# Weight slabs requested as two halves, with the requests of the dense layers paced by landings

### What does this kernel compute?

```python
for i in range(DEPTH):                                   # 2 layers, D_MODEL 1024, SEQ 512, float32
    mod = (silu(c) @ ada_w[i] + ada_b[i])[:, None, :]    # ada_w[i]: 1024 x 6144
    sh1, sc1, g1, sh2, sc2, g2 = jnp.split(mod, 6, axis=-1)
    h = modulate(rms_norm(x, norm_mix_g[i]), sh1, sc1)
    y = dilated_mixture_mixer(h, w_qkv, w_o, pos) if i == 0 else short_conv_mixer(h, w_in, conv_w, w_out)
    x = x + g1 * y
    h = modulate(rms_norm(x, norm_ffn_g[i]), sh2, sc2)
    x = x + g2 * swiglu_ffn(h, ffn_w_in[i], ffn_w_out[i])   # 1024 -> 2 * 2816 -> 1024
return rms_norm(x, final_g)
```

### Which lines change?

Each slab is asked for with two DMAs of half its columns (4 KB a partition instead of 8 KB), and each half of each buffer has a semaphore of its own; whoever reads a slab waits for both. From slab 40 (`FFN_IN0`) on, SP asks for half m, counted through the stream, only when half m-3 has landed.

```diff
--- before.py
+++ after.py
@@ -391,7 +391,7 @@
         ps = ctx.enter_context(nc.psum_tensor("ps", [P, 8, 512], F32))
         flat = ps[:, :, :].rearrange("p b n -> p (b n)")
 
-        raw_in = [sem(f"raw_in{i}") for i in range(RING + MORE)]
+        half_in = [[sem(f"half{c}_in{i}") for i in range(RING + MORE)] for c in (0, 1)]
         ada_in = [sem(f"ada_in{i}") for i in range(ARING + 2 * len(HEAD_SLOTS))]
         x_in = [sem(f"x_in{i}") for i in range(4)]
         xown_in = sem("xown_in")
@@ -507,6 +507,8 @@
             return (n - first) % COLUMN_BANKS
 
         ALL = slice(0, SLAB)
+        IN_FLIGHT, PACED_FROM = 3, FFN_IN0
+        HALVES = (slice(0, SLAB // 2), slice(SLAB // 2, SLAB))
         FREED = ((tile_done, LAST_KEYS),) * 6 + ((y_done, len(MIXES)),) * 2 + ((pv_done, QUARTERS),) * 2 + (
             (mod_ready, JOBS * KT),) * 3
         block = ctx.enter_context(nc.Block())
@@ -525,7 +527,11 @@
                     sp.wait_ge(mod_ready, head_chunks(slot))
                 elif slot >= RING:
                     sp.wait_ge(*FREED[slot - RING])
-                sp.dma_start(raw(n, ALL), wstream[n]).then_inc(raw_in[slot], 16)
+                for i, c in enumerate(HALVES):
+                    if n >= PACED_FROM:
+                        m, part = divmod(2 * n + i - IN_FLIGHT, 2)
+                        sp.wait_ge(half_in[part][RAW_SLOT[m]], 16 * RAW_USE[m])
+                    sp.dma_start(raw(n, c), wstream[n][:, c]).then_inc(half_in[i][slot], 16)
 
             def load_chunk(c):
 
@@ -572,7 +578,8 @@
                         continue
                     if HI_BEFORE[n] is not None:
                         act.wait_ge(tile_done, last_tile(HI_BEFORE[n]))
-                    act.wait_ge(raw_in[RAW_SLOT[n]], 16 * RAW_USE[n])
+                    for c in (0, 1):
+                        act.wait_ge(half_in[c][RAW_SLOT[n]], 16 * RAW_USE[n])
                     nc.scalar.copy(hi(n, ALL), raw(n, ALL)).then_inc(hi_ready, 1)
 
             act.wait_ge(small_in, 48)
@@ -952,7 +959,8 @@
                 if split(n):
                     pe.wait_ge(lo_ready, SPLIT_NO[n] + 1)
                 else:
-                    pe.wait_ge(raw_in[RAW_SLOT[n]], 16 * RAW_USE[n])
+                    for c in (0, 1):
+                        pe.wait_ge(half_in[c][RAW_SLOT[n]], 16 * RAW_USE[n])
 
             def turn_tokens(k):
```

### What did one profiled run look like?

One profiled execution on the slowest core, in us unless ns is written; L12 is line 12 of the kernel. 1 busy time (PEld: TensorE's weight loads), 2 busy tenths in 40 slices (PEclk: granted clock), 3 DMA queues, 4 the chain that ended last, 5 costly groups with the idle time before them and its releaser, 6 DMA issues.

```text
span 623.7 us, 18655 instructions; the slowest of 8 cores (614.6 to 623.7 us)
## 1 busy us (share of the span) xinstructions
PE 466.4 (75%) x8608; PEld 420.1 (67%) x8608; DVE 270.9 (43%) x570; ACT 104.9 (17%) x233; POOL 0.2 (0%) x4
## 2 busy tenths in 40 slices
PE   2318399799979998879966656666666775877996
PEld 0017288788868887669866546666666774877996
DVE  0795559679957898995513200000012212000002
ACT  3250121233022304031222100001000001000100
POOL 0000000000000000000000000000000000000000
PEclk9758699899989998998988899889888777777887
DMA  7999999988999899978999999999999999899000
GB/s 216 337 326 323 333 325 304 297 295 270 323 331 340 265 322 334 345 226 265 329 339 331 344 319 335 340 335 343 336 315 340 337 337 338 281 340 326 5 3 20
DMA packets 34542, 183.53 MB, mean 294 GB/s; under 512 B 5280, under 2 KB 5536, under 8 KB 18848
## 3 DMA queue, kind: packets, MB, share of 16 engines
q1 hardware_dynamic: 34464, 182.33, 88.2%
HBM read 182.05 MB, written 0.26 MB: 292 GB/s over the span
## 4 chain that ended last, share of the span: by engine, by line
PE 54%; DVE 15%; issue 15%; DMA 12%; ACT 2%; SPq 2%; DVEq 0%; ACTq 0%
PE ps L1149 23%; DMA ada_ring<-adaw 12%; PE ps L1185 8%; DVE ada_ring L746 5%; PE ps L1077 5%; PE ps L1047 3%; PE ps L1049 3%; PE ps L1048 3%; PE ps L1070 2%; PE ps L1019 2%; PE ps L1088 2%; DVE w_raw L746 2%; PE ps L1035 1%; DVE rope_b L806 1%; DVE w_lo L738 1%
## 5 line engine op out<-in xcount | busy, mean ns | idle before, releaser
L746 DVE CUSTOM_DVE_ANT_0 ada_ring<-ada_ring,cond,ada_bias 128x1024 f32<-128x1024 f32 x88 | 109.7, 1281 | 53.3 <-DMA ada_ring<-adaw 52.6
L1149 PE MATMUL ps<-h_own,w_raw_more 128*64 128x66 f32 (+1 forms) x2304 | 86.2, 244 | 40.1 <-issue 35.9
L1149 PEld LDWEIGHTS ps<-h_own,w_raw_more 128*64 128x64 f32 x2304 | 83.1, 158 | 42.6 <-issue 42.6
L893 DVE TENSOR_TENSOR hidden<-gate,ps 128x132 f32<-128x132 f32 (+1 forms) x22 | 6.4, 290 | 135.1 <-PE ps L1149 135.1
L1149 PE MATMUL ps<-h_own,w_raw 128*64 128x66 f32 (+1 forms) x1280 | 50.3, 250 | 17.7 <-issue 15.6
L1149 PEld LDWEIGHTS ps<-h_own,w_raw 128*64 128x64 f32 x1280 | 48.6, 165 | 18.8 <-issue 18.8
L1047 PE MATMUL ps<-h_hi,w_hi 128*128 128x512 f32 x128 | 51.7, 404 | 3.1 <-DVE rope_b L806 3.1
L1070 PE MATMUL ps<-h_near,w_raw 128*64 128x68 f32 x768 | 30.8, 244 | 30.9 <-DMA w_raw<-wstream 18.9
L1070 PEld LDWEIGHTS ps<-h_near,w_raw 128*64 128x64 f32 x768 | 28.4, 153 | 34.5 <-issue 26.3
L1049 PE MATMUL ps<-h_lo,w_hi 128*128 128x512 f32 x128 | 50.0, 391 | 0.0
L1048 PE MATMUL ps<-h_hi,w_lo 128*128 128x512 f32 x128 | 49.9, 390 | 0.0
(11 more groups left out here) (89 smaller groups left out, 524.8 us busy)
## 6 DMA issues: line engine op xcount, KB each, us to landing
w_raw<-wstream SPq DMA_DIRECT2D x68, 1024.0 KB, 14.6
w_raw_more<-wstream SPq DMA_DIRECT2D x54, 1024.0 KB, 22.1
ada_ring<-adaw SPq DMA_DIRECT2D x88, 512.0 KB, 9.1
w_raw<-adaw SPq DMA_DIRECT2D x8, 512.0 KB, 18.2
x_all<-xT SPq DMA_DIRECT2D x4, 512.0 KB, 10.3
cond<-cb SPq DMA_DIRECT2D x1, 512.0 KB, 3.9
x_own<-xown SPq DMA_DIRECT2D x1, 264.0 KB, 6.5
cos<-rope SPq DMA_DIRECT2D x1, 256.0 KB, 18.6
```

The lines of the kernel that those rows point to most:

```text
L746: nc.vector.tensor_tensor_reduce(ada(c), ada(c), cond[:, :], 1.0, bias[:, m:m + 1], ALU.mult, ALU.add, modv[:, m:m + 1]).then_inc(mod_read ...
L1149: last = nc.tensor.matmul(ps[half(b), bank, blk * m:blk * m + m], raw(n, w), src[:, k, cols], start=(k == 0), stop=(k == KT - 1))
```

### How long did it take before?

| | before |
|---|---|
| time, median of 2 runs | 628.01 us (626.54 to 629.49) |
| the profiled execution's own time | 625.54 us |
| its span on the slowest core (core 7) | 623.7 us (all cores 614.6 to 623.7) |
| PE busy | 466.4 us (75%) |
| DVE busy | 270.9 us (43%) |
| ACT busy | 104.9 us (17%) |
| share of 16 DMA engines, `hardware_dynamic` queue | 88.2% |
| moved | 183.53 MB, mean 294 GB/s |
| PE of the chain that ended last | 54% |
| "issue" of the chain that ended last | 15% |
| DMA of the chain that ended last | 12% |

### Did it help?

Run time went up by 7.9%.

The changed kernel takes 677.25 us (median of 11 runs) against 627.39 us (10 runs) for the kernel before, 1.079 times as long, 95% interval 1.0758 to 1.0822. The forecast was 593 us. In some executions of every kernel the cores of one die show a lower granted clock and the time is some per cent longer; medians here are over all executions, ratios over the others, and a profile of such an execution is read on the other die. The profiled execution took 676.36 us, its longest span is 674.5 us on core 4, and all cores lie between 667.8 and 674.5 us. PE is busy for 472.8 us, 6 us more than before, so nearly all of the added time is waiting.

A forecast was written before the change was run, and what follows sets the result against it. PE was to become bound by transfers: they end at 576 us, last slab 2 us, PE's end to span's 6.7 us, giving 585 us; plus 4 us median excess and 4 us pacing loss, 593 us, range 584 to 624.

The forecast's parts named there:

- PE is held by its instructions before the change: From the first dense layer on, PE's 2.70 us stands on "issue" are waits for its own instructions behind full DMA.
- the stalls shrink by half because less is queued: In the paced stretch, PE's stall halves; two slabs of PE work take 5.3 us, their transfers 6.3 us.
- the pacing fits inside what is queued and costs 2% of the rate: In the paced slab requests, a 3.7 us refill loop fits inside 4.7 us queued; 2%, 4 us, allowed for lost rate.
- What the prediction expected at the end: At the stream's end, PE, before some 40 us behind, becomes bound by transfers; the last slab takes 2 us after them.
- the strongest way to slower: In the paced loop, unequal engines stretch it to 6 us: 262 GB/s, an end near 645 us; chance of slower 0.07.

### Why was the prediction wrong?

**The main cause.** From the first dense layer on only three half slabs, 1.57 MB, may be under way. A half then takes 6.2 us from request to landing, so a core receives 3 x 0.524 MB / 6.2 us = 254 GB/s, where it received 332 GB/s before. The 82 slabs from the first dense layer on are 86 MB: 339 us and not 259 us, by this reckoning 80 us more. Measured over the cores, the last weights land 86.4 us later than before, and 74.9 us later than with halves that are not paced (662.4 against 587.5 us); PE used to run 41.1 us behind the transfers and absorbs 36.9 us of that; the remaining 49.5 us are the slowdown (677.25 against 627.39 us). Changing only the depth confirms it: with two, three, four and six halves under way the rate is 212, 252, 299 and 327 GB/s, and the time 22% longer (one execution), 7.9% longer, and with four and six within 1.1% of before. With halves and no pacing it is 0.1% longer, at 330 GB/s.

**Right: PE is held by its instructions before the change.** The prediction read PE's 2.7 us on "issue" after every 127 matmul records as a fetch of instructions. In all the kernels, as long as PE has weights in hand, these stalls stand 127 records apart, in the middle of slabs; the packet records show 68 instruction packets of 16,384 bytes each, before and after. They also show the cause directly: at the stalls over 0.7 us in the first 1,400 records of the first dense layer, on all cores, PE goes on 1.4 us after such a packet has ended (10th to 90th percentile 1.3 to 1.5 us), in the kernel before and in every other one. That the profile shows no name for this wait is why "issue" must be read by where it falls. The Trainium skill, page "Runtime: NRT & Kernel Launch", section "Instruction fetch mechanics", says that a sequencer refills in blocks of 16 KiB, 256 instructions, through a DMA queue of its own; the trace agrees. It also says that crossing a block is mostly hidden; here it is not, at 2.7 us a block.

**Wrong in its cause: the stalls shrink by half because less is queued.** The prediction took the fetch to stand behind all that is queued. The first eight blocks of the first dense layer (1,016 matmul records, medians over the cores) show how far this goes:

| kernel | share of the DMA engines | time | of it stalls between blocks |
|---|---|---|---|
| before | 1.00 | 56.7 us | 19.0 us |
| halves, not paced | 1.00 | 51.3 us | 13.8 us |
| six halves under way | 0.99 | 50.2 us | 13.3 us |
| four | 0.98 | 49.8 us | 11.9 us |
| two whole slabs under way | 0.91 | 50.7 us | 13.9 us |
| three (the change) | 0.89 | 47.4 us | 11.5 us |
| two | 0.71 | 40.0 us | 4.1 us |

The largest step under full engines, 19.0 to 13.8 us, comes with the split alone, although a half still takes 19.4 us to land; the ranges over the cores, 17.5 to 23.2 and 11.1 to 16.2 us, do not overlap. Whether the smaller packets or the doubled requests do it was not parted, and with whole slabs, two under way, they are 13.9 us too, at a lower share of the engines. From there to four halves under way, where a half lands in 6.8 us, the stalls lose only 1.9 us more, less than the cores differ among themselves. With three halves they are down to 11.5 us, not far from half, and only with two, where the engines stand idle for a good part, do they shrink to 4.1 us; that is bandwidth lost. The Trainium skill, "DMA: Bandwidth & Descriptors", section "Queues, rings and completion order", says that an engine goes round the queue rows that have work, a packet at a time; by that rule the depth of another row's queue would not matter, and the runs with halves not paced, six and four agree, at 13.8, 13.3 and 11.9 us.

**Wrong, and what decided the sign: the pacing fits inside what is queued and costs 2% of the rate.** The prediction set a loop of 3.7 us (2.1 us to see a landing, issue and start, taken from a lone store of 128 KB, and 1.6 us to move half a slab) against 4.7 us of queue, and put the loss at 2%, 4 us. The loss was 24% of the rate and 86.4 us of transfers. The same sum can be put as two halves left, 3.1 us, when a landing is seen, against 2.1 us to refill: a margin of 1 us. It was not there. A half takes 6.2 us from request to landing. Beyond the pure transfer time of what is under way (by an estimate 1.56 us a half, at 336 GB/s) that is 1.4 to 1.7 us more with three halves, where nothing more should show; it is 1.8 to 1.9 us with two, 0.6 to 1.0 us with four, and 0.1 to 0.5 us with six.

The packet records divide the loss against halves that are not paced (330 GB/s) into two about equal parts. The engines are busy for 87.4% of the time and not 99.4%, and a 4 KB packet takes 228 ns in the mean and not 198 ns; 0.88 x 0.87 is 0.76, and so is 252 over 330. For the idle part, the 16 engines are not even: the 16 signals of one half come 1.9 us apart (median, 380 to 560 us), so an engine that is early has done with much of what is left before SP learns of the landing, and then idles. How this part divides into signal, issue, start and unevenness was argued and not measured apart. Why the packets take longer is open. With two halves under way most of the loss is idleness (67.9%, 210 ns), with four nearly all of it is longer packets (97.7%, 215 ns).

What the prediction expected at the end did come, by another way: PE ends right behind the transfers, 4.2 us and not 41.1 us, but mostly because the transfers are slower.

**Right in kind, not in weight: the strongest way to slower.** It was named as unequal engines stretching the loop to 6 us, 262 GB/s and 645 us, with a chance of 7%. The loop was 6.2 us, the rate 254 GB/s; that unevenness is what stretches it stays argued. Its time was short by 32 us, mostly because it took 72 slabs to be left at 346 us, 4.0 us each, which ends at 634 us; 82 are paced from about 317 us (median core), 4.2 us each, which ends at 662 us.

**Not foreseen: the order in SP's queue.** The last chunk of the modulation stands behind the first paced halves and is asked for 37 us later (345.3 against 308.5 us), and PE begins the first dense layer 19 us later. With halves that are not paced it is 18.5 and 9 us, so about half comes from the split. This did not set the end: PE ends 4.2 us behind the last landing, whenever it began.

### What carries over to other kernels?

Before pacing requests by landings, divide: bytes under way, by the time from request to landing with that much under way, is the rate; compare with what is left queued when a landing is seen, one request less than the number allowed, and leave room for engines that finish 2 us apart. Here 2.1 MB was the least that kept the time within 2%, at 299 GB/s, and 3.1 MB, of the depths tried, the first that nearly held the rate, at 327 GB/s against 332. A consumer's lag behind its transfers hides a lower rate only until it is used up, so a depth that looks free in one stage need not be so in all. A stall for instructions under full DMA engines is not cured by a shorter queue: here splitting each transfer in two took 5.2 us off it in eight blocks, and shortening the queue from there to four halves 1.9 us. A wait that the profile only calls "issue" can be told by what it ends behind: 1.4 us behind an instruction packet here, or 0.09 us behind a landing.

### What did the runs show of the hardware?

A half slab of 512 KB lands in 5.0, 6.4, 6.8 and 9.5 us with two, three, four and six under way, and the share of the DMA engines (67.9%, 87.4%, 97.7%, 98.2%) overstates the rate that is left: 87.4% of the engines' time moved 252 GB/s, where 97.0% had moved 332 GB/s. In the packet records a 4 KB packet takes 159 ns in the median in every kernel with halves, but 228 ns in the mean with three halves, 198 ns with halves not paced, 210 ns with two and 215 ns with four; why the mean is highest with three was not looked for. An instruction packet of 16,384 bytes takes 0.92 to 0.96 us in the median in all the kernels, and TensorE goes on 1.4 us after its end; what differs is when the packet starts, in the median 4.7 us after PE began the block before it in the kernel before, 4.2 us with halves not paced, 3.3 us with three and 2.2 us with two. Pieces of 4 and 8 KB move at the same rate when enough is queued (330 and 332 GB/s).
